# Normalising after the product in the first four blocks of two projections of a two-layer stream step

## What was changed

The residual tiles are multiplied by the norm's weight alone (`xw_ffn`, `xw_ret`) right behind each add. The first four blocks of the feed-forward's and of the retention's input projection take these tiles instead of `hT`. The frames' factor `rstd` is multiplied on their results by VectorE: on both halves of the first gated pair, and on the four tiles of q and k of the first head. TensorE sums the squares behind the first of the four blocks; the first half of the squares is taken after four adds. `hT` is made as before and is used from the fifth block on. The semaphore of the load of the first constants is merged with that of the inputs.

```diff
 # TensorE
-            pe.wait_ge(sem["abo_added"], 8)
-            norm()
-            def ffn_up(first, fresh=False):
+            def ffn_up(first, fresh=None, x=hT):
                 for b in range(4):
...
-                    t[...].made(gemm(ps[:, b, 0:T], s, 128 * (b % 2), 256, hT, fresh=fresh and b == 0))
+                    t[...].made(gemm(ps[:, b, 0:T], s, 128 * (b % 2), 256, x, fresh=fresh if b == 0 else None))
+                    if first and b == 0:
+                        norm()
-            ffn_up(True, True)
-            ffn_up(False)
+            pe.wait_ge(sem["shifts_out"], 1)
+            ffn_up(True, "x_scaled", xw_ffn)
+            ffn_up(False, "normed")
...
-            pe.wait_ge(sem["ffn_added"], 8)
-            norm()
 # TensorE, head(first), block b
+                    if first and b < 2:
+                        pe.wait_ge(sem["ffn_added"], 5 + b)
-                    t[...].made(gemm(ps[:, b % 2, 0:T], s, 128 * (b % 2), 256, hT, fresh=first and b == 0))
+                    t[...].made(gemm(ps[:, b % 2, 0:T], s, 128 * (b % 2), 256, xw_ret if first and b < 4 else hT,
+                                     fresh={0: "x_scaled", 4: "normed"}.get(b) if first else None))
+                    if first and b == 0:
+                        norm()
 # ScalarE
-            act.wait_ge(sem["abo_added"], 8)
-            norm(1)
+            act.wait_ge(sem["mixed"], 1)
+            act.wait_ge(sem["unit_used"], 29)
+            norm_squares("abo_added")
+            norm_root()
...
+                        t["ffn_gated"].next(act)
+                        t["ffn_silu"].made(A(fsil[:, b, :], fsil[:, b, :], ACT.Silu))
...
-            act.wait_ge(sem["ffn_added"], 8)
-            norm(2)
+            norm_squares("ffn_added")
...
+                    if b == 0 and first:
+                        norm_root()
 # VectorE
                 t["abo_added"].made(ins)
+                t["abo_added"].wait(dve)
+                t["x_scaled"].made(v.tensor_scalar(xw_ffn[:, b, :], xT[:, b, :], norm_columns(1)[:, b:b + 1], None, ALU.mult))
...
-            norm(1)
+            t["roots"].next(dve)
+            link(v.reciprocal(rstd[:, 1, :], rstd[:, 0, :]))
+            for b in range(2):
+                t["ffn_gated"].made(tt(fsil[:, b, :], ps[:, b, 0:T], rstd[:, 1, :]))
+            norm_out(1)
+            for b in range(2):
+                link(tt(gT[:, b, :], ps[:, 2 + b, 0:T], rstd[:, 1, :]))
+            for b in range(2):
+                t["ffn_made"].made(tt(gT[:, b, :], fsil[:, b, :], gT[:, b, :]))
...
                     t["ffn_added"].made(tt(xT[:, 4 * half + n, :], ...))
+                    t["ffn_added"].wait(dve)
+                    t["x_scaled"].made(v.tensor_scalar(xw_ret[:, 4 * half + n, :], xT[:, 4 * half + n, :], norm_columns(2)[...], None, ALU.mult))
...
 # VectorE, head(h, last), ahead of the rotation
+                if last is None:
+                    link(tt(rqk[:, :, :], rqk[:, :, :], rstd[:, 1, :].unsqueeze(1).to_broadcast([P, 4, T])))
```

More of the change, by code:

```diff
@@ L148 @@
 SEMAPHORES = """
-    unit_used in_ones in_x in_rows slot_free ret_stored routes_known normed squares square_sums x_copied
+    unit_used in_x in_rows slot_free ret_stored routes_known normed squares square_sums x_copied
     x_turned vec_turned first_block in_lora ga_block gate_in gate_blocks lora_in gate_out lora_out lora_mixed
@@ L160 @@
     rw_kroot rw_yis rw_centred shifts_out ret_centred ret_buffer logits_centred logits_exp x_silu final_squares
-    final_out dve_chain places_moved stored x_shift x_up x_kept x_rows y_begun
+    final_out dve_chain x_scaled ffn_gated places_moved stored x_shift x_up x_kept x_rows y_begun
 """
@@ L292, in program @@
         fsil = sb("fsil", [P, 2, T], F)
+        xw_ffn = sb("xw_ffn", [P, KD, T], F)
         F.close()
@@ L309, in program @@
         rS = sb("rS", [P, 2, 2, 512], R)
+        xw_ret = sb("xw_ret", [P, KD, T], R)
         R.close()
@@ L387, in columns @@
                 return [(lambda s: ring[:, s, 0:KD * n].rearrange("p (k n) -> p k n", k=KD), w[:, k0:k0 + KD, bass.ds(c0, n)])]
-            sp.dma_start(const[:, 0:256], a["const"][:, 0:256]).then_inc(sem["in_ones"], 16)
+            sp.dma_start(const[:, 0:256], a["const"][:, 0:256]).then_inc(sem["in_x"], 16)
             for g in range(2):
@@ L502, in take, with gemm @@
                 return k % RING
-            def gemm(out, slot, c0, width, rhs, start=True, stop=True, ks=KD, m=P, fresh=False):
+            def gemm(out, slot, c0, width, rhs, start=True, stop=True, ks=KD, m=P, fresh=None):
                 w = ring[:, slot, 0:ks * width].rearrange("p (k n) -> p k n", k=ks)
@@ L508, in gemm @@
                     if fresh:
-                        t["normed"].next(pe)
+                        t[fresh].next(pe)
                     ins = nc.tensor.matmul(out, w[:, k, c0:c0 + m], rhs[:, k, :], start=start and k == 0, stop=stop and k == ks - 1)
@@ L535, in norm @@
                 t["square_sums"].made(ins)
-            pe.wait_ge(sem["in_ones"], 16)
-            pe.wait_ge(sem["in_x"], 48)
+            pe.wait_ge(sem["in_x"], 64)
             for k in range(KD):
@@ L552, in _ @@
             s = take()
-            t["first_block"].made(gemm(ps[:, 0, 0:T], s, 0, 256, hT, fresh=True))
+            t["first_block"].made(gemm(ps[:, 0, 0:T], s, 0, 256, hT, fresh="normed"))
             t["unit_used"].made(gemm(ps[:, 1, 0:T], s, 128, 256, hT))
@@ L833, in ffn_up @@
                         s = take()
-                    t["unit_used" if b % 2 else "first_block"].made(gemm(ps[:, b, 0:T], s, 128 * (b % 2), 256, hT, fresh=fresh and b == 0))
-            ffn_up(True, True)
-            ffn_up(False)
+                    t["unit_used" if b % 2 else "first_block"].made(gemm(ps[:, b, 0:T], s, 128 * (b % 2), 256, x, fresh=fresh if b == 0 else None))
+                    if first and b == 0:
[3 more added lines that the diff above has]
+            ffn_up(False, "normed")
             with pe.Fori(0, 3) as i:
@@ L885, in head @@
                         s = take()
-                    t["unit_used" if b % 2 else "first_block"].made(gemm(ps[:, b % 2, 0:T], s, 128 * (b % 2), 256, hT, fresh=first and b == 0))
+                    if first and b < 2:
+                        pe.wait_ge(sem["ffn_added"], 5 + b)
+                    t["unit_used" if b % 2 else "first_block"].made(gemm(ps[:, b % 2, 0:T], s, 128 * (b % 2), 256, xw_ret if first and b < 4 else hT,
+                                                                         fresh={0: "x_scaled", 4: "normed"}.get(b) if first else None))
+                    if first and b == 0:
+                        norm()
                     if b == 1 and not first:
@@ L1105, in leave, with norm_squares, norm_root @@
                     t[name].leave(n)
+            def norm_squares(added=None):
+                for k in (0, 4):
+                    if added:
+                        act.wait_ge(sem[added], k + 4)
+                    t["squares"].made(A(yT[:, k:k + 4, :], xT[:, k:k + 4, :], ACT.Square))
+            def norm_root():
+                t["square_sums"].next(act)
+                t["roots"].made(A(rstd[:, 0, :], ps[:, 7, 0:T], ACT.Sqrt, bias=eps(EPS), scale=1.0 / D))
             def norm(r):
                 t["x_ready"].next(act)
[L1110 to L1113, removed]
+                norm_squares()
+                norm_root()
             act.dma_start(const[:, 256:], a["const"][:, 256:]).then_inc(sem["in_const"], 16)
@@ L1281, in ffn_up @@
                 for b in range(2):
+                    if first:
+                        t["unit_used" if b else "first_block"].k += 1
+                        t["ffn_gated"].next(act)
+                        t["ffn_silu"].made(A(fsil[:, b, :], fsil[:, b, :], ACT.Silu))
+                        continue
                     t["unit_used" if b else "first_block"].next(act)
-                    if not first:
-                        t["ffn_made"].next(act)
+                    t["ffn_made"].next(act)
                     t["ffn_silu"].made(A(fsil[:, b, :], ps[:, b, 0:T], ACT.Silu))
@@ L1431, in norm, with norm_out @@
                 link(v.reciprocal(rstd[:, 1, :], rstd[:, 0, :]))
+                norm_out(r)
+            def norm_out(r):
                 w = norm_columns(r)
@@ L1688, in _ @@
                 t["abo_added"].made(ins)
-            t["x_ready"].made(v.memset(epsb[:, 4:5], 0.0))
-            norm(1)
+                t["abo_added"].wait(dve)
+                t["x_scaled"].made(v.tensor_scalar(xw_ffn[:, b, :], xT[:, b, :], norm_columns(1)[:, b:b + 1], None, ALU.mult))
             t["first_block"].k = 1 + 4
             t["unit_used"].k, t["unit_used"].base = 29, 0
+            t["roots"].next(dve)
+            link(v.reciprocal(rstd[:, 1, :], rstd[:, 0, :]))
+            for b in range(2):
+                t["unit_used" if b else "first_block"].next(dve)
```

(12 more changed lines are left out.)

## The program it belongs to

```python
def rmsnorm(x, g):
    y = x * lax.rsqrt(jnp.mean(x * x, axis=-1, keepdims=True) + EPS)
    return y * g
...
y = jnp.concatenate([oa, yb], axis=-1) @ w['ab_w_out'][i]
x = x + y
x = x + swiglu(rmsnorm(x, w['norm_ffn'][layer]), w1, w3, w2)    # (silu(h @ w1) * (h @ w3)) @ w2
...
h = rmsnorm(x, w['norm_mix'][layer])                            # layer 1
u = h @ w['ret_w_in'][i]                                        # q, k, v, g of four heads
q = rotary(q, pos); k = rotary(k, pos) * RET_DK ** -0.5
```

## Where the time went without the edit

| | before |
|---|---|
| median of 3 runs, us | 1869.92 |
| lowest and highest, us | 1863.2, 1872.89 |
| span of the profiled execution, us | 1863.3 |
| TensorE matmul, busy | 1716.4 us (92%) |
| VectorE, ScalarE, busy | 359.4 us (19%), 258.7 us (14%) |
| chain of waits by engine | TensorE 84%, DMA 7%, VectorE 5%, ScalarE 2% |
| retention weights, 1 MB, issue to landing (median) | 5.1 us |
| feed-forward weights, 1 MB, issue to landing (median) | 5.3 us; 26.9 us between 440 and 530 us |
| moved between 440 and 530 us | 22.53 MB by GpSimd's queue, 8.20 MB by the weights' |

### Profiler output for the unedited kernel

One profiled execution on the slowest core, in us unless ns is written; L12 is line 12 of the kernel. 1 busy time (PEld: TensorE's weight loads), 2 busy tenths in 40 slices (PEclk: granted clock), 3 DMA queues, 4 the chain that ended last, 5 costly groups with the idle time before them and its releaser, 6 DMA issues.

```text
span 1863.3 us, 41443 instructions
## 1 busy us (share of the span) xinstructions
PE 1716.4 (92%) x18521; PEld 1305.2 (70%) x18521; DVE 359.4 (19%) x871; ACT 258.7 (14%) x532; POOL 90.4 (5%) x113
## 2 busy tenths in 40 slices
PE   5787889878789999899999898999999999999997
PEld 3466777666567777677777676867777776677764
DVE  2323656641100000202202113101000010000002
ACT  2412222110000000112211002101011010011012
POOL 0000000006100000000000001000000000000060
PEclk9888999889999999989999897899999999999999
DMA  4122112007954334333333117699999999999994
GB/s 140 34 76 59 35 35 68 1 1 246 356 192 135 124 124 146 114 104 114 122 122 117 67 65 284 261 414 418 423 420 418 423 417 424 417 424 419 419 410 191
DMA packets 167249, 408.93 MB, mean 219 GB/s; under 512 B 9914, under 2 KB 95457, under 8 KB 167074
## 3 DMA queue, kind: packets, MB, share of 16 engines
q1 hardware_dynamic: 151398, 364.20, 50.8%
q0 software_dynamic: 10720, 35.35, 5.3%
q10 hardware_dynamic: 5084, 8.73, 1.4%
HBM read 373.30 MB, written 34.95 MB: 219 GB/s over the span
## 4 chain that ended last, share of the span: by engine, by line
PE 84%; DMA 7%; DVE 5%; ACT 2%; issue 1%; POOL 0%; ACTq 0%; DVEq 0%; SPq 0%; POOLq 0%
PE ps L510 27%; PE ps L1025 22%; PE ps L1049 11%; PE ps L849 5%; DMA ring<-in_ffn_w 3%; PE ps L1054 1%; PE ps L639 1%; DMA xring<-in_moe_w 1%; DMA ring<-in_ab_w_out 1%; PE ps L534 1%; PE ps L708 1%; DVE rsc L1423 1%; PE ps L761 1%; PE ps L773 1%; PE ps L618 1%
## 5 line engine op out<-in xcount | busy, mean ns | idle before, releaser
L510 PE MATMUL ps<-hT,ring 128*128 128x288 f32 x1792 | 461.5, 420 | 47.7 <-DMA ring<-in_ffn_w 16.2
L510 PEld LDWEIGHTS ps<-hT,ring 128*128 128x128 f32 x1792 | 351.3, 197 | 152.6 <-issue 40.7
L1025 PEld LDWEIGHTS ps<-hx,xring 128*64 128x64 f32 x11264 | 429.7, 137 | 14.6 <-issue 14.5
L1025 PE MATMUL ps<-hx,xring 128*64 128x88 f32 x11264 | 432.7, 240 | 1.5 <-ACT hx_next L1365 0.8
L1049 PE MATMUL ps<-xring,gx_ 128*32 128x512 f32 x1440 | 210.8, 596 | 3.3 <-DMA xring<-in_moe_w 3.2
L1050 PE MATMUL ps<-xring,gx_ 128*32 128x512 f32 x480 | 210.6, 596 | 0.0
L1049 PEld LDWEIGHTS ps<-xring,gx_ 128*32 128x32 f32 x1440 | 57.8, 110 | 140.6 <-issue 135.0
L1423 DVE TENSOR_TENSOR gx_<-xsil,ps 128x352 f32<-128x352 f32 (+2 forms) x48 | 23.4, 491 | 367.1 <-PE ps L1025 367.1
L849 PE MATMUL ps<-gT,ring 128*128 (+1 forms) x352 | 85.6, 406 | 0.7 <-DVE gT L1423 0.7
L849 PEld LDWEIGHTS ps<-gT,ring 128*128 128x128 f32 x352 | 66.8, 190 | 19.5 <-DVE gT L1423 1.1
L510 PE MATMUL ps<-yR,ring 128*128 128x288 f32 x256 | 66.2, 422 | 6.8 <-DVE yR L1423 6.8
(11 more groups left out here) (387 smaller groups left out, 1491.5 us busy)
## 6 DMA issues: line engine op xcount, KB each, us to landing
xring<-in_moe_w SPq DMA_DIRECT2D x128, 1408.0 KB, 9.5
xring<-in_moe_w SPq DMA_DIRECT2D x48, 1536.0 KB, 10.6
ring<-in_ret_w_in SPq DMA_DIRECT2D x24, 1024.0 KB, 5.1
ring<-in_ffn_w SPq DMA_DIRECT2D x22, 1024.0 KB, 5.3
xring<-in_moe_w SPq DMA_DIRECT2D x16, 1024.0 KB, 10.1
ring<-in_ab_w_in SPq DMA_DIRECT2D x24, 512.0 KB, 3.8
y_rows<-yx POOLq DMA_DIRECT2D x33, 352.0 KB, 24.0
x_rows<-yx POOLq DMA_DIRECT2D x33, 352.0 KB, 24.7
```

Source lines behind the costliest of these rows:

```text
L510: ins = nc.tensor.matmul(out, w[:, k, c0:c0 + m], rhs[:, k, :], start=start and k == 0, stop=stop and k == ks - 1)
L1025: ins = nc.tensor.matmul(ps[m:m + 64, bank, c0 + c * CAP:c0 + (c + 1) * CAP], w[:, x, (b0 + c) * P + m:(b0 + c) * P + m + 64], hx[:, k, :] ...
```

## A guess before measuring

The prediction took TensorE to set the end (busy 92% of the span, 84% of the chain of waits). With 6.4 us at the retention and 0 to 2 at the feed-forward, it summed 1869.9 - 6.5 = 1863.4 us, range 1856 to 1869.

## On the chip

Run time stayed within half a per cent, down by 0.47%.

| | before | after |
|---|---|---|
| median of 20 runs each, us | 1864.76 | 1849.64 |
| lowest to highest, us | 1846.45 to 1875.87 | 1837.21 to 1862.97 |
| ratio after / before, 95% interval | | 0.9953 [0.993, 0.9976] |
| span of the profiled execution, us | 1863.3 | 1861.3 |

A forecast was written before the change was run, and what follows sets the result against it.

The forecast's parts named there:

- the term for the retention's start: Retention's start: first block at about 747.7 us, sums 4.1 us, projections formerly from 758.19; 6.4 us come off.
- the assumption that all behind it keeps its length: Behind the retention's start: nothing waits on a fixed time, later heads follow TensorE, expert weights are asked for after the router.
- At the feed-forward's start TensorE waits for weights, 0 to 2 us: Feed-forward's start: zeroing stores share the DMA engines, pairs start some 13 us apart as weights land; gain 0 to 2 us.
- 1869.9 us: Whole kernel: the time before the change, from which the forecast took 6.5 us.
- The strongest way to the other side: Retention, before block 4: late ScalarE and VectorE chains, scaling delays rotation; about 4 us more, 1874 us; slower: chance 0.07.

## Review

### Why the prediction was wrong

The change took 15.1 us off by the medians of 20 runs (1864.76 to 1849.64), where 6.5 had been forecast, and the time fell below the range. The main cause is the retention's start: from the feed-forward's last matmul to the first head's turning of v, 49.0 us became 39.9, in every trace that has the retention part without idle matmuls added. With that part alone the kernel took 1847.99 us; with the feed-forward part alone 1868.9, no gain. Two steps failed, the size of the term for the retention's start and the assumption that all behind it keeps its length; and the base was 5.2 us too high.

- "At the feed-forward's start TensorE waits for weights, 0 to 2 us": held, with no gain that the runs can tell from none. From the end of the mixer's output projection to the first pair that follows GpSimd's stores of zeros it took 68.3 to 70.4 us in three traces with that part and 69.3 to 72.5 in five without. The weights kept landing 13 us apart, and each pair began within 0.2 us of its load's landing. With that part alone the first block did begin sooner after that projection, 6.1 instead of 9.3 us, as soon as its weights had landed, and the pairs behind it gave that back in waits for weights. Between 440 and 530 us the queue of these stores moved 6,963 packets with 22.53 MB and the weights' queue 8,134 with 8.20 MB, nearly the same number of packets. The Trainium skill, DMA: Bandwidth & Descriptors (Queues, rings and completion order), says that each engine goes round the queues it has work for packet by packet; by that rule the trace agrees, and the queue of larger packets gets more of the bytes.
- "6.4 us come off at the retention's start": the mechanism held, the size did not; 9.1 came off. The forecast left out 1.7 us: the first blocks after the old norm ran 36.85 us, and 35.16 when TensorE was kept busy. It also started the first block 0.8 us too late (1.4 us after the feed-forward's end instead of 0.60), because it took the first weight load to be issued at 742.47 us, where the start of the timeline's window had cut off an earlier one at 738.59. Of the 9.1 us, 5.8 are waits and 3.3 the lower clock: with every wait kept and idle matmuls in them, the stretch fell to 45.7 us. The loads of the kernel before, from a window that starts earlier:

```profile
738.59 8.13 SPq L383 DMA_DIRECT2D ring<-in_ret_w_in  x3
```

- "Nothing behind waits on a fixed time: the later heads follow TensorE", so that a gain passes on unchanged: this step failed. The heads' own length isn't fixed. A head whose thin attention matmuls (weights of 32 rows, outputs of 32 columns) meet the lower clock takes 72.6 us instead of 66.2 among the first three, and the fourth some 5.5 us more; eight traces show two, one or none of the four. Both traces with the old, idle norm had two; those with the retention part or with idle matmuls in the norm had none to two. By the medians 15.1 - 9.1 = 6.0 us lie behind the start. That size is not sure: the ratio of 0.9953 is 8.8 us and leaves nothing for it, while with the retention part alone the ratio of 0.9922 is 14.5 us (8.9 to 20.1).
- "1869.9 us" as the base was the median of three runs; that of 20 is 1864.76. The sum took off 6.5 us where its terms gave 6.4 and, at the feed-forward, 0 to 2. The forecast time of 1863.4 is 13.8 us above the measured one: 5.2 by the base, 2.6 by the start, 6.0, by difference, by what follows.
- The strongest way to the other side, a wait before the fifth block, did not come: the eight normed tiles were ready at 762.2 us, the fifth block began at 767.6. The scaling of four tiles did not hold up TensorE either: the rotation behind it ended at 773.9 us, and TensorE took its result at 788.3.

Why the last 6 us go with the change is not settled. Keeping TensorE busy at the old norm took 5.3 us off the mean time, 2.0 more than its stretch explains; the retention part with 9.4 us of idle matmuls behind it stayed 3.8 us below the mean of 57 runs of before with an equally long stretch. Both point to the idle norm as part of it, both intervals include no change, and no run told it from chance. That the scatter goes with TensorE's clock is shown: over the 57 runs of before, time falls by about 1.6 us for each 0.001 of mean granted clock, over the 20 of after by 1.5. The Trainium skill, TensorE: Matmul & The Clock Gate (What's actually happening), says that the clock is throttled by default, that activity releases it, and that the chip's watching does not start with the kernel, so that one kernel differs from run to run. The traces agree that one kernel differs: two traces of the whole change have two slow heads and one, two of the kernel before with idle matmuls none and one. Being busy by the profile did not keep the clock here, as the last section shows.

### What to carry to other kernels

A scale per column commutes with a matmul: multiply by what is known at once and put the factor that needs a reduction on the result, so that the reduction runs beside the first blocks. It pays only where the norm ends the wait; here it paid 9.1 us in front of the retention and nothing in front of the feed-forward, where the next weight loads set the pace. An idle gap can cost more than its length, here 3.3 us for two waits of 3.0 and 3.2: price the slower work behind it too, and where runs scatter by more than the change is worth, take the base from many runs and compare stages.

### What the runs showed of the hardware

TensorE's granted clock fell in a stretch in which it was never idle. In the kernel before the window from 815.6 to 831.8 us, the end of the first head's attention and the blocks after it, is busy throughout:

```profile
815.60:831.80 16.20, 16.20 (x54) 13.06 (x54) 1.28 (x1) 2.15 (x2) 2.20 (x3) 0.58 0.27 98
```

0.58 lies between the levels of 1.2 GHz (0.50) and 2.4 GHz (1.00): most of the stretch was at the lower one. Among what ran before it fell were products with weights of 32 rows and outputs 32 columns wide, which other executions ran at full clock, as the one with the retention part alone did (1.00 from 807.5 to 821.9 us). That these products lower the clock is not shown.

Waits of the old norm did not always lower the clock either. In front of the feed-forward TensorE waited 2.0 and 3.2 us in all five traces with the old norm there; the sums between took 4.12 us in three of them and 5.81 in two. In front of the retention, after a wait of 3.0 us, they took 5.62 and 5.77 us in the two traces without idle matmuls.

The experts' pace did not depend on when they began: in all eight traces 687 to 692 us passed from the first expert to the end, and over the first 627.2 us of that the DMA moved 413 GB/s before and 410 after.
